# Modulation products of a two-layer diffusion step: another order, and a reordered router

**Profiler page.** One profiled execution on the slowest core, in us unless ns is written; L12 is line 12 of the kernel. 1 busy time (PEld: TensorE's weight loads), 2 busy tenths in 40 slices (PEclk: granted clock), 3 DMA queues, 4 the chain that ended last, 5 costly groups with the idle time before them and its releaser, 6 DMA issues.

```text
span 1640.1 us, 22216 instructions
## 1 busy us (share of the span) xinstructions
PE 1447.2 (88%) x8446; PEld 826.6 (50%) x8446; DVE 668.2 (41%) x1238; ACT 463.7 (28%) x774; POOL 305.2 (19%) x291
## 2 busy tenths in 40 slices
PE   5999989888899879999768999898789975999994
PEld 4556566676654523333245565676675542333333
DVE  1251126576513423343234612475871143334344
ACT  2232116523102322222123312363321032222222
POOL 4000009733100100000100000495430001000002
PEclk9999999989999899999869999999999996999997
DMA  8932110045033699971491211104151038899305
GB/s 233 356 89 78 52 53 4 29 128 134 2 128 123 224 370 375 346 268 39 166 334 26 52 53 50 56 1 130 50 112 52 1 127 321 316 388 353 136 39 218
DMA packets 125567, 246.44 MB, mean 150 GB/s; under 512 B 23744, under 2 KB 98040, under 8 KB 112920
## 3 DMA queue, kind: packets, MB, share of 16 engines
q1 hardware_dynamic: 106352, 187.49, 34.0%
q0 software_dynamic: 9088, 29.92, 5.2%
q10 hardware_dynamic: 10024, 27.61, 4.3%
HBM read 217.74 MB, written 27.26 MB: 149 GB/s over the span
## 4 chain that ended last, share of the span: by engine, by line
PE 75%; DVE 8%; ACT 5%; DMA 5%; POOL 3%; issue 3%; ACTq 0%; DVEq 0%; SPq 0%; POOLq 0%
PE ps L1510 23%; PE ps L1931 16%; PE ps L1958 8%; PE ps L1554 5%; ACT scr L646 3%; PE ps L1630 3%; POOL scr L579 3%; PE ps L1765 3%; DMA ring<-in_w_ada_dram 2%; PE ps L1916 2%; PE ps L1825 2%; PE ps L1690 1%; DVE hT L1274 1%; PE ps L1653 1%; PE ps L1788 1%
## 5 line engine op out<-in xcount | busy, mean ns | idle before, releaser
L1931 PE MATMUL ps<-wx,hT 128*64 x576 | 264.2, 613 | 15.5 <-ACT wx L646 13.0
L1510 PE MATMUL ps<-hT,ring 128*128 128x512 f32 x960 | 265.2, 438 | 8.4 <-ACT hT L646 7.0
L1933 PE MATMUL ps<-wx,hT 128*64 128x512 f32 x576 | 264.2, 613 | 0.0
L1510 PEld LDWEIGHTS ps<-hT,ring 128*128 128x128 f32 x960 | 147.8, 193 | 128.2 <-issue 126.6
L1931 PEld LDWEIGHTS ps<-wx,hT 128*64 128x64 f32 x576 | 78.1, 141 | 171.1 <-issue 167.6
L1510 PE MATMUL ps<-pT,ring 128*128 128x512 f32 (+1 forms) x512 | 138.8, 434 | 0.0
L1958 PE MATMUL ps<-wx,i_tok 128*64 x288 | 132.9, 605 | 5.0 <-DVE scr L1452 5.0
L579 POOL TENSOR_SCALAR scr<-scr,st 128x640 f32<-128x640 f32 (+1 forms) x80 | 128.8, 1632 | 42.8 <-DVE st L1147 42.7
L1959 PE MATMUL ps<-scr,i_tok 128*64 128x512 f32 x288 | 132.9, 605 | 0.0
L1554 PE MATMUL ps<-ring,cond 128*32 128x256 f32 x768 | 108.2, 433 | 23.0 <-DMA ring<-in_w_ada_dram 12.0
L620 POOL DMA_INDIRECT scr<-h_rows,slot_tok x28 | 27.5, 982 | 509.5 <-PE ps L1916 232.0
(11 more groups left out here) (247 smaller groups left out, 2117.8 us busy)
## 6 DMA issues: line engine op xcount, KB each, us to landing
ring<-in_w_ada_dram SPq DMA_DIRECT2D x48, 1024.0 KB, 5.6
wx<-in_w_gate_dram SPq DMA_DIRECT2D x32, 1024.0 KB, 6.1
wx<-in_w_up_dram SPq DMA_DIRECT2D x32, 1024.0 KB, 9.4
wx<-in_w_down_dram SPq DMA_DIRECT2D x32, 1024.0 KB, 9.5
y_rows<-scr ACTq DMA_DIRECT2D x36, 512.0 KB, 8.3
ring<-in_w_in_dram SPq DMA_DIRECT2D x14, 1024.0 KB, 9.9
h_rows<-scr ACTq DMA_DIRECT2D x10, 512.0 KB, 2.6
c_dft_s<-const_dft_s_dram SPq DMA_DIRECT2D x2, 2048.0 KB, 14.1
```

Of the source, the lines that this page charges most:

```text
L1510: ins = mm(out[:, a:b], lhs, rhs[:, a:b], start=start, stop=stop, **kw)
L1931: mm(bank(2 + j)[0:TS, :].rearrange("p (w n) -> p w n", w=2), xk[:, j, k, 0:TS], w_a[:, :, k, :], start=(k == 0), stop=(k == KC - 1))
L1933: last = mm(bank(2 + j)[TS:P, :].rearrange("p (w n) -> p w n", w=2), xk[:, j, k, TS:P], copy_gu[:, :, k, :], start=(k == 0), stop=(k == KC ...
```

**Old kernel.**

| what | value |
|---|---|
| median of three runs | 1642.86 us |
| profiled execution: its time / its span | 1642.17 us / 1640.1 us |
| TensorE busy | 1447.2 us (88%) |
| VectorE busy | 668.2 us (41%) |
| ScalarE busy | 463.7 us (28%) |
| GpSimd busy | 305.2 us (19%) |
| products (line 1554): busy, idle before them | 108.2 us, 23.0 us |
| of the chain that ended last: products | 4.9% |
| of that chain: transfers of `w_ada` | 2.3% |
| read from HBM | 217.74 MB |

**Computes.**

```python
def _modulation(cond, w_ada, b_ada):
    m = jnp.einsum('bd,de->be', jax.nn.silu(cond), w_ada) + b_ada
    return tuple(jnp.split(m[:, None, :], 6, axis=-1))

def _block(x, mods, ...):
    shift1, scale1, gate1, shift2, scale2, gate2 = mods
    h = _rms(x, norm1_w) * (1 + scale1) + shift1
    p = jnp.einsum('bld,de->ble', h, w_in)
    ...                                   # attention, recurrence, Fourier mixing
    x = x + gate1 * jnp.einsum('blm,md->bld', mix, w_out)
    h2 = _rms(x, norm2_w) * (1 + scale2) + shift2
    x = x + gate2 * _hier_moe(h2, w_gr, b_gr, w_er, b_er, w_gate, w_up, w_down)
    return x, k, v, s_f, s_b
```

**Change tried.** The 48 items are numbered through. Eight items (shift1, scale1) come ahead of the first projection. The next 12 (gate1, shift2, scale2) run within the recurrence of each layer. Around the router of layer 0 come nine (gate2 of layer 0, five items of layer 1), around that of layer 1 four (its gate2). The last three items that layer 1 needs at its start are loaded into a slot of `wx` that experts have left, and multiplied after the last expert step. In the router, the counts are summed ahead of the ranks in a bank of their own and the last row transposes come after them; each row block for DRAM has its own buffer; the list of tokens per slot is copied out earlier in VectorE's order.

```diff
-ADA_HALF, IN_ITEMS, OUT_ITEMS = 12, 9, 4
-ADA_EARLY = 6
+ADA, IN_ITEMS, OUT_ITEMS = 24, 9, 4
+ADA_IN, ADA_HEADS = 8, 12
+ADA_MID, ADA_LATE = (9, 4), 3
 def weight_stream():
-    s = []
+    s = [("ada", n) for n in range(ADA_IN)]
     for l in range(DEPTH):
-        if l == 0:
-            s += [("ada", l, i) for i in range(ADA_HALF)]
+        n = ADA * l + ADA_IN
         s += [("in", l, i) for i in range(IN_ITEMS)]
-        s += [("ada", l, ADA_HALF + i) for i in range(ADA_HALF)]
+        s += [("ada", n + i) for i in range(ADA_HEADS)]
         s += [("out", l, i) for i in range(OUT_ITEMS)]
-        if l + 1 < DEPTH:
-            s += [("ada", l + 1, i) for i in range(ADA_EARLY)]
-        if l + 1 < DEPTH:
-            s += [("ada", l + 1, i) for i in range(ADA_EARLY, ADA_HALF)]
+        s += [("ada", n + ADA_HEADS + i) for i in range(ADA_MID[l])]
     return s
...
-        hrow = scr_flat[:, 0:2048].rearrange("p (b d) -> p b d", b=2)
+        hrow = [scr_flat[:, D * t:D * t + D] for t in range(2)] + [pT_flat[:, 6144 + D * t:6144 + D * t + D] for t in range(TT - 2)]
...
+        def ada_row_mid(m):
+            return bank((4, 4, 2, 3, 4)[m] if m < 5 else 4 + m % 2, 256)
+        def late_slot(j):
+            return wx[:, AT_DFT + 2048 * j:AT_DFT + 2048 * j + 2048]
...
@@ SyncE, experts(l) @@
-                if l + 1 < DEPTH:
-                    sp.wait_ge(ada_ps, (l + 1) * 2 * ADA_HALF + ADA_EARLY)
+                sp.wait_ge(ada_ps, ADA * l + ADA_IN + ADA_HEADS + ADA_MID[l])
                 for e in (2, 3):
                     load_gate_up(l, e)
                     load_down(l, e)
...
                 landed_down(l, NE - 2)
+                if l + 1 < DEPTH:
+                    sp.wait_ge(dn_ps, gone[1])
+                    for j in range(ADA_LATE):
+                        load_ada(late_slot(j), ADA * (l + 1) + ADA_IN - ADA_LATE + j, late_ada)
                 landed_down(l, NE - 1)
...
@@ ScalarE @@
-                if l + 1 < DEPTH:
-                    ada(l + 1, 0, 0, ada_row_next(0))
+                ada_mid(0)
                 root(l, 1)
                 shift(l, 1)
+                ada_mid(1)
+                ada_mid(2)
                 act.wait_ge(lgt_ps, l + 1)
                 A_(lgt, ps[0:64, 0:TOK], ACT.Identity, bias=brT[:, l:l + 1]).then_inc(lgt_sb, 1)
-                if l + 1 < DEPTH:
-                    ada(l + 1, 0, 1, ada_row_next(1))
+                ada_mid(3)
+                if ADA_MID[l] > 4:
+                    ada_mid(4)
...
@@ VectorE @@
-                seq(V.tensor_scalar(cnt, bank(6, 16, 80), 1.0 / TS, None, ALU.mult))
+                seq(V.tensor_scalar(cnt, bank(7, 16, P), 1.0 / TS, None, ALU.mult))
...
+                dve.wait_ge(tb_ps, l + 1)
+                V.tensor_copy(slot_tok[:], bank(6, MT, P)).then_inc(tb_ok, 1)
                 V.tensor_scalar(tile_at, where, float(EXPERT_AT[0]), None, ALU.add)
...
-                dve.wait_ge(tb_ps, l + 1)
-                V.tensor_copy(slot_tok[:], bank(6, MT, P)).then_inc(tb_ok, 1)
...
@@ TensorE @@
+                def mid_product(m):
+                    n = mid + m
+                    w = item(ITEM["ada", n]) if m < ADA_MID[l] else late_slot(m - ADA_MID[l])
+                    ada_product(n, w, ada_row_mid(m), mid + (0, 1, 0, 0, 2)[m] if m < 5 else n - 1)
+                pe.wait_ge(x_mid, l * 2 * KC + 12)
+                mid_product(0)
...
-                if l + 1 < DEPTH:
-                    ada_product(l + 1, 0, 1, ada_row_next(1), before + 1)
+                mid_product(1)
+                mid_columns(0)
+                for m in range(2, min(5, ADA_MID[l])):
+                    mid_product(m)
                 for k in range(0, KC, 2):
                     pe.wait_ge(h_ok, 2 * KC * (2 * l + 1) + 2 * (k + 2))
...
+                mid_columns(1)
+                mid_columns(2)
                 pe.wait_ge(lgt_sb, l + 1)
...
-                for t in range(TT):
+                def rows_out(t):
...
+                rows_out(0)
+                pe.wait_ge(lg_sb, l + 1)
+                mid_columns(3)
+                rows_out(1)
+                if ADA_MID[l] > 4:
+                    mid_columns(4)
+                rows_out(2)
+                rows_out(3)
+                pe.wait_ge(rt_m, 3 * l + 2)
+                mm(bank(7, 16, P), ones[:], rt[:, 380:396], start=True, stop=True).then_inc(rk_ps, 1)
                 pe.wait_ge(rt_m, 3 * l + 1)
...
+                rows_out(TT - 1)
+                for m in range(5, min(7, ADA_MID[l])):
+                    mid_product(m)
...
+                for m in range(5, ADA_MID[l]):
+                    mid_columns(m)
+                    if m + 2 < ADA_MID[l]:
+                        mid_product(m + 2)
...
                 if l + 1 < DEPTH:
                     pe.wait_ge(dn_sb, MT * (l + 1))
-                    ada(l + 1, ada_row_next, ADA_EARLY, ADA_HALF)
+                    pe.wait_ge(late_ada, 16 * ADA_LATE)
+                    for m in range(ADA_MID[l], ADA_MID[l] + ADA_LATE + 1):
+                        if m < ADA_MID[l] + ADA_LATE:
+                            mid_product(m)
+                        if m > ADA_MID[l]:
+                            mid_columns(m - 1)
```

More of the change, by code:

```diff
@@ L359, in ada_row @@
             return bank(2 + i % 2, 256)
-        def ada_row_next(i):
-            return bank(4 if i == 1 else 4 + i % 2, 256)
+        def ada_row_mid(m):
+            return bank((4, 4, 2, 3, 4)[m] if m < 5 else 4 + m % 2, 256)
         ada_row_heads = bank(7, 256, P)
-        HEADS_MODS = 3 * P
+        MODS_AT = 3 * P
+        def late_slot(j):
+            return wx[:, AT_DFT + 2048 * j:AT_DFT + 2048 * j + 2048]
         def item_dmas(n):
-            kind, l, i = STREAM[n]
-            return 4 if kind == "in" and IN_ORDER[i] < 2 else 3 if kind == "out" else 1
+            kind, *at = STREAM[n]
+            return 4 if kind == "in" and IN_ORDER[at[1]] < 2 else 3 if kind == "out" else 1
         landed, slot_total = [], [0] * RING
@@ L378, in free_slot @@
         def free_slot(eng, n):
-            kind, l, i = STREAM[n]
+            kind, *at = STREAM[n]
             if kind == "ada":
-                eng.wait_ge(ada_ps, l * 2 * ADA_HALF + i + 1)
+                eng.wait_ge(ada_ps, at[0] + 1)
             elif kind == "in":
-                eng.wait_ge(proj_ps, 2 * (l * IN_ITEMS + i + 1))
+                eng.wait_ge(proj_ps, 2 * (at[0] * IN_ITEMS + at[1] + 1))
             else:
-                eng.wait_ge(op_ps, 2 * (l * OUT_ITEMS + i + 1))
+                eng.wait_ge(op_ps, 2 * (at[0] * OUT_ITEMS + at[1] + 1))
         def slot(n):
@@ L484, in experts, with load_ada @@
                 sp.wait_ge(dn_ps, MT * (l + 1))
[L486 to L489, removed]
+            def load_ada(dst, n, s):
+                l, i = divmod(n, ADA)
+                sp.dma_start(dst.rearrange("p (k n) -> p k n", k=KC),
+                             A["w_ada"][l].rearrange("(k p) n -> p k n", p=P)[:, :, 256 * i:256 * i + 256]).then_inc(s, 16)
+            for n, (kind, *at) in enumerate(STREAM):
+                if kind == "ada" and at[0] % ADA == ADA_IN + ADA_HEADS:
+                    first_expert(at[0] // ADA)
+                if (kind, *at) == ("in", 1, 0):
                     experts(0)
                 dst, s = next_item(n)
+                if kind == "ada":
+                    load_ada(dst, at[0], s)
+                    continue
+                l, i = at
                 cols = dst.rearrange("p (k n) -> p k n", k=KC)
-                if kind == "ada":
-                    sp.dma_start(cols, A["w_ada"][l].rearrange("(k p) n -> p k n", p=P)[:, :, 256 * i:256 * i + 256]).then_inc(s, 16)
-                elif kind == "in":
+                if kind == "in":
                     if l > 0 and i == 0:
@@ L521, in _ @@
                 if (kind, i) == ("in", 4):
+                    if l > 0:
+                        sp.wait_ge(ada_ps, ADA * l + ADA_IN)
                     sp.dma_start(K["dft_s"][:], C["dft_s"]).then_inc(dft_in, 16)
@@ L722, in shift, with ada @@
                            bias=mods[:, l, 3 * which, k, g:g + 1]).then_inc(h_ok, 1)
-            def ada(l, half, i, row):
-                n = (2 * l + half) * ADA_HALF + i
+            def ada(n, row):
                 act.wait_ge(ada_ps, n + 1)
@@ L729, in ada @@
                     act.wait_ge(ada_tr, n - 1)
-                A_(mrow[:, i % 2, :], row[0:64, :], ACT.Copy).then_inc(ada_sb, 1)
+                A_(mrow[:, n % 2, :], row[0:64, :], ACT.Copy).then_inc(ada_sb, 1)
             def evacuated(l, u):
@@ L776, in _ @@
                 if l == 0:
-                    for i in range(ADA_HALF):
-                        ada(0, 0, i, ada_row(i))
+                    for i in range(ADA_IN):
+                        ada(i, ada_row(i))
                 act.wait_ge(mods_ok, 2 * l + 1)
@@ L871, in _ @@
                             if d == 0 and i >= 1:
-                                ada(l, 1, 6 * p + i - 1, ada_row_heads)
```

(84 more changed lines are left out.)

23 lines of the change are left out of this document (7 added, 16 removed).

**Estimate beforehand.** The prediction took TensorE to wait for modulation products and their weights where the change acts. Prologue -11, end of first layer -29, first router +3, second router -1 took 1642.9 to about 1605 us, range 1596 to 1613.

**After the run.** Change in run time: -1.7%.

The changed kernel takes 1610.99 us (median of four runs, 1608.56 to 1613.39), the kernel before 1641.55 us in the runs beside it (median of four, 1635.46 to 1645.13): a ratio of 0.9826, with a 95% interval of 0.98 to 0.9851. That is 30.6 us less.

What follows compares the result with a forecast made beforehand.

Steps and rivals of the forecast that it cites:

- the end of the first layer: End of layer 1: without the 25.91 us weight wait, three late products on chip fit beside the gather; 29 us gained.
- the first router: First router: three products more, logits delayed some 6 us, about half returned by reordered transposes; 3 us lost.
- the second router: Second router: four products in TensorE's idle time, its reordering gaining slightly more; 1 us gained.
- the prologue: Prologue: with eight products the eighth's columns end near 54.8 us instead of 65.85; first projection about 11 us earlier.
- the sum: Whole kernel: 1642.9 - 11 - 29 + 3 - 1 = about 1605 us.
- the second layer's end: End of layer 2: same gather without products, 15.7 us from last store (1605.14) to update (1620.87).
- The wait that I named: First router: product five reuses product two's bank, emptied after ScalarE's 16 shifts; logits behind it delayed some 6 us.
- the reordering gives back half: First router: reordered rank and row transposes return about half of the logits' delay of some 6 us.
- The other side: Layer end stays gather-bound, its 29 us stay; first router's held logits and expert loads cost over 14 us: 1650 us (slower: 0.01).

**Why the prediction was right, and where it was off.**

The forecast was 1605 us, 38 us under the 1642.9 us known then, in a range of 1596 to 1613 us, and faster by over 0.3% with a chance of 0.97; measured are 1610.99 us against 1641.55 us, 30.6 us less, and 33.6 us less between the two profiled executions. The mechanisms were right, and two sizes were off on the costly side: the end of the first layer gave 23.2 us instead of 29, the first router cost 4.8 us instead of 3. That the total stays in the range is in part luck: the second router gave 2.4 us more than forecast, the prologue 0.3 us and the stages left out of the sum 0.6 us.

**The main cause.** The gain comes mainly from the end of the first layer, where six 1 MB items of modulation weights were requested only after the last expert step and ScalarE's weighting of the gathered rows stood behind the last of their products. That stage, from the end of the last expert step's result copy to the first projection of the second layer, fell from 68.9 to 45.7 us, 23.2 us of the 33.6 us between the two profiled executions. With six items put back there through the ring, in the otherwise changed kernel, the stage took 64.9 us and the kernel 1632.9 us: the gain was nearly gone (2.7 to 5.8 us of that fell to the first router, where the same edit let the next experts' loads come ahead of a gather). With three items through the ring it took 50.7 us, with three on chip 45.7 us, and with these three multiplied twice over 45.5 us. So 14.2 us come from taking three items out of the end of the layer (64.9 - 50.7), 4.9 us from having the other three on chip early (50.7 - 45.7), and none from TensorE's work; each of these holds to some 1.3 us, as the stage took 44.5 to 47.0 us in three executions that leave it as it is. How the 14.2 us divide between the transfers beside the gathers and ScalarE's weightings behind the last product isn't shown: with six items the rows had all landed by 831.6 us and the last weight by 833.8 us, and no run moved the weightings ahead of the products' copies. What is left of the 23.2 us, 4.1 us between the old kernel and the variant with six, isn't separated by a run: there the same arrangement of weights gave 68.9 and 64.9 us, and 3.5 us of that stand ahead of the first weighting (40.6 and 37.1 us after the last copy).

**The prologue, forecast 11 us earlier.** Right: the first projection starts 11.3 us earlier. With twelve products put back ahead of it (and none at the second router), the way from the first product to the projection grew from 21.8 to 32.3 us and the kernel took 1624.3 us. No loss of the earlier start shows in the stage behind it: with eight products it took 449.5 us, with twelve 448.5 us, in the old kernel 452.4 us.

**The end of the layer, forecast 29 us less.** The mechanism was right, and the first residual update does come 27.4 us sooner (17.8 us after the last copy instead of 45.1 us). The size is the step that failed: I priced the way from the last store to the first update by the second layer's end, at 15.7 us, and took the way from there to the next projection as unchanged. The first took 17.7 us, as that store landed in 4.55 us and not in 2.62 us; why is open. The second grew from 23.8 to 28.0 us. Before, the last gather had landed (11.2 us after its issue at 823.91 us) 13 us ahead of the first update at 848.44 us; now updates and gathers run side by side, and ScalarE's program weights all five row blocks ahead of the first square for the next layer's norm, so TensorE waits 5.29 us for squares whose inputs are there. With the squares put between the weightings the stage took 41.9 us and that wait was 1.25 us; in the kernel's time (1608.0 us) this didn't show. The second layer's end, which I took as the model, has no squares. I also laid the cost at the door of weights that aren't on chip; the runs put three quarters of what they separate on the number of transfers (14.2 of 19.1 us).

**The first router, forecast 3 us more.** It took 4.8 us more. The wait that I named is the cause: the fifth product waits for the bank of the second, which ScalarE empties after its 16 shifts, and the logits stand behind it; they came 7.5 us later, where I had said 6. With the fifth product behind the logits the stage took 46.9 us, the old kernel's 46.7 us, with nine products in it instead of six. That the reordering gives back half was generous: 4.8 of 7.5 us stayed, and in four other executions with the same products there, at 52.0 to 54.5 us, 5.3 to 7.8 us.

**The second router, forecast 1 us less.** It was 3.4 us less. Its four products cost nothing clear of the noise: from the sums of squares to the first expert matmul it took 46.7 us without them, with them 45.3 us in the changed kernel and 45.3 to 47.2 us over six executions, in the old kernel 48.7 us. So about 1.9 us come with the reordered router and its row buffers; that the products themselves give something back isn't shown, and which part of the reordering does it wasn't tried.

**What the sum left out.** Both expert stages are longer in the changed kernel, by 1.3 and 2.8 us, and the two stretches of projections and mixing shorter, by 3.0 and 1.9 us, though the change hardly touches them. These nearly cancel. Only the second layer's experts are longer in every variant of the changed kernel (231.5 to 233.6 us over seven, 230.1 us before); the other three stages vary by as much between those variants. In the second layer's experts the matmuls' mean is 616 ns where it was 611 ns, and 608 where it was 598 ns, at a granted clock of 0.97 against 0.98. What shifts it was not tried.

**The other side** was 1650 us, if the gathers bounded the end of the layer so that its 29 us stay, and the first router cost more than 14 us. The last store and the gathers are on the chain there now, but the stage takes 45.7 us, and the router cost 4.8 us.

**What to carry to other kernels.**

A weight that is needed right after a long stage should be asked for during that stage, and as few as possible should be asked for at its end, where the stage's own stores and gathers use the same DMA engines: three transfers more cost 14 us there, the products themselves nothing. When such a wait is removed, read each engine's program order behind it, for work that used to find all its inputs ready now meets them one by one. And before a product is put into idle time, see which bank it reuses and who empties it: a fifth product in the gap held the logits by 7.5 us, and behind them it did no harm.

**What the runs showed of the hardware.**

- TensorE's idle time ahead of a short group of matmuls lengthens the group, and much of that can stay hidden. The 32 logit matmuls of the second router were busy 7.03 us at a mean granted clock of 0.64 after TensorE had stood 5.1 us, so mostly at the lower level of 1.2 GHz. With four products just ahead they were busy some 4.9 us at 1.00, which is 2.4 GHz. The Trainium skill's page "TensorE: Matmul & The Clock Gate", section "Part 1: The HAM clock gate", says that the array's default is the lower clock and that activity releases it; these two stretches agree with it. But the logits wait for ScalarE's 16 shifts: they ended 1.5 us after the last shift without the products and 1.3 us after it with them, and at the first expert matmul no gain clear of the noise is left.
- Transfers that something waits for slow down beside weight loads. The last 512 KB store of expert rows in the first layer landed in 4.55 us in the changed kernel (in 2.7 to 5.2 us over the executions with the late weights on chip), and in 8.1 to 8.7 us beside three or six 1 MB weight loads. A gather of 128 rows landed in 6.3 to 6.4 us (medians) after the change and in 10.3 to 10.8 us beside six weight items. The first gather of the first router took 4.50 us when the loads of the next experts were issued after it (553.79 and 551.50 us), and 8.89 us when they were issued 7.1 us ahead of it (544.21 and 551.32 us). With fewer products to wait for, those loads came earlier, and the router took 57.2 us instead of 51.5 us.
